# One program of two transformer blocks: input product accumulated by model-dimension chunks, first loads in one queue, one bias-row product, negated sliding softmax

## The chip, the cores and the metric

The kernel runs on one core of one Trainium2 chip, as one launch. The metric is the device time of the launch in microseconds (us). Three runs of the kernel before took 1479.36, 1480.1 and 1480.94 us; the median is 1480.1 us.

## The reference, cut to what matters

A first block works on 256 tokens of width 1024 (model dimension D); its output feeds a second block (sparse attention, MLP, compressed and selected attention, MLP). Only the first product of the first block is touched, with the loads ahead of it, the softmax of its sliding attention, and a table of the second block that is made early.

```python
mod = silu(c) @ w_ada + b_ada                  # 6 x 1024 numbers, one vector per launch
shift1, scale1, gate1, shift2, scale2, gate2 = jnp.split(mod, 6, axis=-1)
h = rms_norm(x, g) * (1 + scale1) + shift1
proj = h @ w_in[l]                             # 1024 -> 2320
q_g, k_g, v_g, a_lr, r_g, q_s, k_s, v_s = jnp.split(proj, split_at, axis=-1)
log_a = log_sigmoid(a_lr @ w_gla_alpha + b) / 16
...
sc = q_s k_s - slopes * dist                   # sliding attention, 8 heads, window 128
m = max(max(sc), sink)
p = exp(sc - m);  p = p / (sum(p) + exp(sink - m))
...
bias = rel_bias_2[rel_bucket(dist)]            # second block: one row of 384 values per head
```

## The kernel before, in words

Everything lies with the feature on the partitions: the input `XT` is [128, 8, 256], eight chunks of 128 features by 256 tokens. Five engines run side by side; each instruction waits on semaphores that are written out by hand, so the order on each engine is the order of the code.

**Loads.** Weights come as slots of [128, 1024] float32 (512 KB) into a ring of four (`ring`), loaded by SyncE (SP). A slot is one tile of 128 outputs: its eight 128x128 blocks are the eight chunks of the model dimension. So the first slots' products need all eight chunks of the modulated input. The rows of `w_ada` (48 of 512 KB, one per 128 outputs) come through GpSimd's (POOL's) queue: sixteen at the start (L491), then through the ring `aring` of four (L515). The first ring loads wait in SP for `ada_used` (L454). `cs` (the vector c on all partitions) and `XT` come through ACT's queue; the small tables through SP's (L450).

**Modulation.** VectorE (DVE) multiplies a row of `w_ada` with `cs` and sums it (`modulation`, L2015); rows 2c and 2c+1 give scale and shift of chunk c. ACT squares `XT`, PE sums the squares (L804), ACT takes the root, DVE the inverse, PE spreads it over the partitions (L809), DVE scales each chunk (L2030), ACT applies scale and shift (`h_chunks`).

**Bias row.** Between the spread and the first use of a chunk stand eight products of 32x384 (L816), one per head, each with the head's column spread over 128 partitions (`relb_all`, L2022); ACT copies each out, and later stores [128, 8, 384] to DRAM (L1559), which the second block reads with a shifted stride.

**First product.** PE makes the narrow gate product (16 outputs, L822), then slots 0 to 17 of `w_in`, each with `project` (L632) or `project_tokens` (L644), into one of two banks `entry(e)`; ACT copies each tile out before the bank is used again. From slot 6 (`EARLY`) the sliding attention runs beside the slots, its 20 steps spread over 11 slots (`BESIDE`, `steps_after`): at an even step s PE makes the scores of units s and s+1 (L835), transposes s-4 and s-3 (L845), and multiplies s-6 and s-5 with the values (L857). Scores have two banks, so those of unit w wait until DVE has taken unit w-2's.

**DVE in the attention.** `attend("swa", ...)` does per unit: a copy of the sink (L2086), distance times slope plus score (L2087), the maximum (L1981), then for the unit before the reciprocal (L1986) and the norm (L1992), then `swa_filler(i)`: one row of `w_ada` (i < 12) and from i = 8 a `gla_product`. Ahead of it stand six rows and the decay chain of the gated linear attention (L2047 to L2066), which needs ACT's `zln`. After the last unit PE makes the scores of the gated attention (L888), which wait for all `gla_product`s (`gla_ops`), then slot 17, and at L927 the sum for the next norm. Then come the output product, the retrieval of experts (256 gathers) and the second block.

## Time and profile before

| | us |
|---|---|
| median of three runs | 1480.1 |
| the three runs | 1479.36, 1480.1, 1480.94 |
| span of the profiled execution | 1480.7 |
| PE busy in it | 1311.9 (89%) |
| DVE busy | 933.9 (63%) |
| ACT busy | 655.4 (44%) |
| POOL busy | 390.6 (26%) |
| PE starts its first weight slot | 38.7 |
| last slot of the first product done | 119.15 |
| first gather of experts issued | 177.36 |

The page gives no whole time for the profiled execution beside its span of 1480.7 us; that span lies inside the range of the three runs and 0.6 us above their median. Starts are us from the span's start. "x16" beside a product of eight matmuls is right: a float32 matmul runs as two passes, and each is an instruction. The granted clock is the profile's record of TensorE's clock, 1.00 for 2.4 GHz.

### The profile page before, as it was taken

What the parts mean: (1) busy time and instruction counts of PE and PEld (TensorE: products, weight loads), DVE (VectorE), ACT (ScalarE), POOL (GpSimd) and SP (SyncE); (2) the same over time, 40 slices, a digit from 0 to 9 for tenths busy, and PEclk for the clock granted to TensorE, in tenths of its full rate; (3) what the DMA queues carried; (4) which work ended last, traced back from release to release, by engine and by line L of the source; (5) the groups of instructions that cost most, each with busy time, mean ns of one, the idle gap of its engine ahead of it and who ended that gap; (6) DMA issues with size and microseconds to landing.
All of it is one profiled execution on the core that took longest, in us unless ns stands there. A gap on an engine that the chain in (4) does not pass through costs nothing.

```text
span 1480.7 us, 21207 instructions
## 1 busy us (share of the span) xinstructions
PE 1311.9 (89%) x6932; PEld 936.0 (63%) x6932; DVE 933.9 (63%) x2248; ACT 655.4 (44%) x1801; POOL 390.6 (26%) x432
## 2 busy tenths in 40 slices
PE   6999979888988777878777887999999998999998
PEld 3889934444443222333222476999998987899897
DVE  6678586766667667667754555655556635655555
ACT  3434434344343333333333335545455248544554
POOL 4111144444544444444444142200001005100000
PEclk9999999999999999999999998999999999999999
DMA  8875599999999999999999621665556630445554
GB/s 332 333 254 200 182 422 420 421 421 421 421 421 422 421 422 421 422 421 422 421 422 421 268 89 37 234 219 182 182 182 238 196 102 14 157 149 188 187 185 144
DMA packets 81341, 422.51 MB, mean 285 GB/s; under 512 B 10144, under 2 KB 11472, under 8 KB 48368
## 3 DMA queue, kind: packets, MB, share of 16 engines
q0 software_dynamic: 46656, 303.71, 50.1%
q1 hardware_dynamic: 33280, 114.68, 23.3%
q10 hardware_dynamic: 1328, 3.15, 0.6%
q8 instruction: 42, 0.69, 0.2%
q14 instruction: 35, 0.29, 0.1%
HBM read 418.88 MB, written 2.62 MB: 285 GB/s over the span
## 4 chain that ended last, share of the span: by engine, by line
PE 55%; DMA 27%; DVE 8%; ACT 5%; issue 2%; POOL 1%; DVEq 0%; ACTq 0%; SPq 0%; POOLq 0%
DMA big<-in_experts,R 26%; PE pacc L1136 8%; PE pu L663 6%; PE pu L664 6%; PE pu L665 6%; PE pu L632 3%; DVE big L2380 3%; PE pu L644 2%; PE pacc L663 2%; PE pacc L664 2%; PE pacc L665 2%; PE pacc L720 2%; PE pacc L722 2%; PE pacc L721 2%; ACT L1455 1%
## 5 line engine op out<-in xcount | busy, mean ns | idle before, releaser
L1136 PE MATMUL pacc<-big,early_l 128*128 128x512 f32 x1024 | 492.7, 622 | 119.5 <-ACT early_l L1455 119.2
L1136 PEld LDWEIGHTS pacc<-big,early_l 128*128 128x128 f32 x1024 | 188.1, 195 | 408.4 <-issue 406.1
L2380 DVE CUSTOM_DVE_ANT_0 big<-big,early_h 128x1024 f32<-128x1024 f32 x256 | 311.8, 1224 | 204.9 <-DMA big<-in_experts,R 203.8
L535 POOL DMA_INDIRECT big<-in_experts,R x256 | 288.1, 1125 | 378.7 <-PE pacc L1136 334.3
L436 DVE TENSOR_TENSOR ring_lo<-ring,ring_hi 128x512 fp32r<-128x512 f32 x328 | 214.7, 696 | 195.0 <-ACT ring_hi L429 194.9
L429 ACT ACTIVATE ring_hi<-ring 128x512 fp32r<-128x512 f32 x328 | 187.6, 620 | 123.5 <-PE pu L665 49.4
L1455 ACT ACTIVATE R<-R 128x1 f32<-128x1 f32 x256 | 51.6, 202 | 322.3 <-DVE R L2380 322.1
L663 PE MATMUL pu<-X2h,ring_hi 128*128 128x256 f32 x512 | 146.2, 286 | 3.2 <-DVE big L2497 3.2
L665 PE MATMUL pu<-X2h,ring_lo 128*128 128x256 f32 x512 | 145.6, 284 | 0.0
L664 PE MATMUL pu<-X2l,ring_hi 128*128 128x256 f32 x512 | 145.4, 284 | 0.0
L663 PEld LDWEIGHTS pu<-X2h,ring_hi 128*128 128x128 f32 x512 | 98.9, 193 | 4.2 <-DVE big L2497 3.6
L664 PEld LDWEIGHTS pu<-X2l,ring_hi 128*128 128x128 f32 x512 | 98.9, 193 | 0.3
L1455 ACT ACTIVATE early_l<-early_l,R 128x128 f32<-128x128 f32 x256 | 98.9, 386 | 0.1
L665 PEld LDWEIGHTS pu<-X2h,ring_lo 128*128 128x128 f32 x512 | 98.8, 193 | 0.0
L1455 ACT ACTIVATE early_l<-ident,tk 128x128 f32<-128x128 f32 x256 | 98.6, 386 | 0.0
L663 PE MATMUL pu<-Xh,ring_hi 128*128 128x256 f32 x288 | 86.5, 300 | 7.5 <-DVE Xl L1950 3.2
L664 PE MATMUL pu<-Xl,ring_hi 128*128 128x256 f32 x288 | 82.9, 288 | 0.0
L665 PE MATMUL pu<-Xh,ring_lo 128*128 128x256 f32 x288 | 82.7, 287 | 0.0
L663 PE MATMUL pacc<-act_h,ring_hi 128*128 128x256 f32 x256 | 72.2, 282 | 0.4 <-DVE ring_lo L436 0.3
L664 PE MATMUL pacc<-act_l,ring_hi 128*128 128x256 f32 x256 | 72.0, 281 | 0.0
L665 PE MATMUL pacc<-act_h,ring_lo 128*128 128x256 f32 x256 | 72.0, 281 | 0.0
L1455 ACT ACTIVATE big<-big 128x256 f32<-128x256 f32 (+3 forms) x74 | 34.1, 466 | 78.5 <-DVE big L2497 78.0
(408 smaller groups left out, 2097.4 us busy)
## 6 DMA issues: line engine op xcount, KB each, us to landing
ring<-in_weights SPq DMA_DIRECT2D x216, 512.0 KB, 3.5
big<-in_ada POOLq DMA_DIRECT2D x40, 512.0 KB, 6.3
big<-in_w POOLq DMA_DIRECT2D x12, 512.0 KB, 7.1
big<-in_experts,R POOLq DMA_INDIRECT x256, 20.0
bias_row<-big ACTq DMA_DIRECT2D x1, 1536.0 KB, 19.8
XT<-in_xT ACTq DMA_DIRECT2D x1, 1024.0 KB, 8.2
scr<-in_ada POOLq DMA_DIRECT2D x2, 512.0 KB, 12.3
tk<-in_ada POOLq DMA_DIRECT2D x2, 512.0 KB, 14.0
```

What stands on the lines that cost most here:

```text
L429: nc.scalar.activation(ring_hi[:, n % 2, half], ring[:, n % RING, half], ACT.Copy).then_inc(s["split_hi"], 1)
L436: api.tensor_tensor(ring_lo[:, n % RING, half], ring[:, n % RING, half], ring_hi[:, n % 2, half], ALU.subtract).then_inc(s["split_lo"], 1)
L535: pool.indirect_dma_start(out=pair_rows[:, m % PAIR_SLOTS, :], out_offset=None, in_=experts_d, in_offset=bass.IndirectOffsetOnAxis(ap=expe ...
L632: last = mm(entry(e), slot(n)[:, c * P:(c + 1) * P], rhs[:, c, :], start=(c == 0), stop=(c == C - 1))
L644: last = mm(entry(e)[:, tt * P:(tt + 1) * P], lhs[:, c, tt * P:(tt + 1) * P], slot(n)[:, c * P:(c + 1) * P], start=(c == 0), stop=(c == C ...
L663: mm(out, ring_hi[:, n % 2, w], xh, start=start, stop=False, skip_group_check=True)
L664: mm(out, ring_hi[:, n % 2, w], xl, start=False, stop=False, skip_group_check=True)
L665: return mm(out, ring_lo[:, n % RING, w], xh, start=False, stop=stop, skip_group_check=True)
L720: mm(out, xh[:, rows], ring_hi[:, n % 2, w], start=False, stop=False, skip_group_check=True)
L1136: last = mm(paccf[:, tt * D + half * 512:tt * D + (half + 1) * 512], diagonal[:, m % 16, :], pair_rows[:, m % PAIR_SLOTS, D + half * 512:D ...
L1455: return nc.scalar.activation(out, in_, func, **k)
L2380: v.tensor_tensor_reduce(out=pair_rows[:, m % PAIR_SLOTS, 0:D], in0=pair_rows[:, m % PAIR_SLOTS, 0:D], in1=h2_rows[:, u % TT, :], scale=1. ...
```

## The change: what it does

1. **Slots by chunk.** The first eight slots now hold, for chunk c of the model dimension, its 128 rows by 1024 outputs (sliding q, k, v and gated q). PE takes chunk c as soon as `h_chunks` says so: the narrow product's share, seven matmuls of 256 tokens and two of 128, all accumulating in `pacc`. `log_decay` (before L901) stands inside the last chunk. ACT copies the eight tiles out after chunk 7. `EARLY, BESIDE` become 8, 9: the same 20 steps beside nine slots.
2. **Loads.** SP's queue issues `cs`, `XT` in two halves, then pairs of `w_ada` rows (1 MB each) in turn with the slots. The small tables move to POOL's and ACT's queues.
3. **Bias row.** One product of 8x384 (`relb` itself is the stationary operand), one copy, and a store whose source repeats each of eight partitions 128 times. ACT's wait for it moves ahead of the attention.
4. **Softmax.** ACT makes eight tables slope x distance; DVE makes (table + score) negated and its minimum in one instruction, takes the minimum with the negated sink, and Exp runs with scale -1.
5. **Order.** The decay chain moves from before the attention into fillers 0 to 5, its exponentials (`decay_exps`) behind slots 10, 11 and 12 on ACT; fillers 6 to 16 take eleven rows, and the `gla_product`s move from fillers 8 to 14 to fillers 11 to 16 (two in the last); five rows follow instead of four.
6. **Start of PE.** `full_array(24)` runs 24 matmuls of zeros ahead of everything; ACT loads the Silu table early.

```diff
-EARLY, BESIDE = 6, 11
+EARLY, BESIDE = 8, 9
+EXPS_AFTER = 10
...
+            sp.dma_start(cs, c_d.partition_broadcast(P)).then_inc(s["c_loaded"], 16)
+            for half, sem in enumerate(("x_loaded", "x_late_loaded")):
+                sp.dma_start(XT[:, 4 * half:4 * half + 4, :], xT_d[:, 4 * half:4 * half + 4, :]).then_inc(s[sem], 16)
+            for c in range(RING):
+                pair_load(c)
+                ring_load(c)
+            pair_load(4)
+            pair_load(5)
+            sp.wait_ge(s["slots_used"], 1)
+            ring_load(4)
+            pair_load(6)
+            sp.wait_ge(s["slots_used"], 2)
+            ring_load(5)
+            pair_load(7)
+            for c in range(6, C):
+                sp.wait_ge(s["slots_used"], c + 1 - RING)
+                ring_load(c)
...
             pe.wait_ge(s["casts_made"], 1)
+            full_array(24, pu[:, 1, 0:T])
+            pe.wait_ge(s["cols_loaded"], 16 * 3)
+            mm(pu[0:NH, 0, 0:BROW], relb[0:NB, 0:NH], oneh[0:NB, :], start=True, stop=True).then_inc(s["row_psum"], 1)
...
-            for h in range(NH):
-                if h >= 2:
-                    pe.wait_ge(s["row_copied"], h - 1)
-                mm(row_bank(h)[:, 0:BROW], relb_all[0:NB, h, :], oneh[0:NB, :], start=True, stop=True)\
-                    .then_inc(s["row_psum"], 1)
...
             for c in range(C):
                 pe.wait_ge(s["h_chunks"], c + 1)
+                last = mm(pn[0:16, 0:T], walr[:, c, :], HTf[:, c, :], start=(c == 0), stop=(c == C - 1))
+                if c == C - 1:
+                    last.then_inc(s["narrow_psum"], 1)
+                wait_slot(c)
+                w = slot(c)
+                for j in range(7):
+                    last = mm(pacc[:, j, :], w[:, j * P:(j + 1) * P], HTf[:, c, :], start=(c == 0 and j % 2 == 0),
+                              stop=(c == C - 1), skip_group_check=True)
+                    if c == C - 1 and j == 4:
+                        log_decay()
+                for tt in range(TT):
+                    last = mm(pacc[:, 7, tt * P:(tt + 1) * P], HTf[:, c, tt * P:(tt + 1) * P], w[:, 7 * P:C * P], start=False,
+                              stop=(c == C - 1), skip_group_check=True)
+                last.then_inc(s["slots_used"], 1)
...
+            act.dma_start(row_dram, bass.AP(tensor=row.tensor, offset=row.offset, ap=[list(row.ap[0]), [0, P], [1, BROW]]))\
+                .then_inc(s["row_stored"], 16)
+            act.wait_ge(s["consts_made"], 1)
+            for h in range(SH):
+                f(swa_table[:, h, :], ndist, ACT.Copy, scale=2.0 ** (-8.0 * (h + 1) / SH))
...
+            modulation(0, 2)
             dve.wait_ge(s["roots"], NORM["n1"])
             v.reciprocal(R[:, 0:TT], R[:, 0:TT]).then_inc(s["inverses"], 1)
+            modulation(2, 2)
             dve.wait_ge(s["spreads"], 1)
+            normed_chunk(0)
+            normed_chunk(1)
+            for c in range(2, C):
+                modulation(2 * c, 2)
+                normed_chunk(c)
...
             def swa_filler(i):
+                if i < 6:
+                    decay_part(i)
+                else:
+                    modulation(2 * C + i, 1)
+                if 11 <= i:
+                    gla_product(i - 11)
+                if i == 16:
+                    gla_product(i - 10)
```

PE from its start. In each row "pu", "pm", "pn" and "pacc" are banks in PSUM, "big" holds most tables and the modulated input, "ring" the weight slots. Before:

```order
L804 MATMUL pn<-ones,sq 128x1 x16
L809 MATMUL pm<-ident,R 128x128 x2
L816 MATMUL pacc<-big 128x384 x8
L822 MATMUL pm<-big 16x256 x8
L632 MATMUL pu<-big,ring 128x256 x8
L901 MATMUL pn<-big 16x256 x2
```

Now, to the end of chunk 1 (chunks 2 to 7 repeat it, the last with `log_decay` inside):

```order
L814 MATMUL pu<-zeros 128x256 x24
L819 MATMUL pu<-big 8x384
L824 MATMUL pn<-ones,sq 128x1 x16
L830 MATMUL pm<-ident,R 128x128 x2
L844 MATMUL pn<-big 16x256
L850 MATMUL pacc<-big,ring 128x256 x7
L855 MATMUL pacc<-ring,big 128x128 x2
```

The eight bias-row products (L816) have left the way to the first slot; one (L819) stands ahead of the sums, and the weight slot is read within the chunk.

ACT behind the last chunk, now ("stats" holds the softmax's maxima and sums):

```order
L1478 ACTIVATE big<-pn 16x256
L1478 ACTIVATE big<-pu,cols 128x256 x2
L1478 ACTIVATE big<-pacc 128x256 x8
L1478 ACTIVATE big<-big 128x512
L1478 ACT_TABLE_LOAD
L1478 ACTIVATE big<-big 128x512
L1478 ACT_TABLE_LOAD
L1478 ACTIVATE big<-big,ones 128x512
L1478 ACTIVATE big<-pu 128x256
L1478 ACT_TABLE_LOAD
L1478 ACTIVATE big,stats<-big,stats 128x129 x2
```

Before, the same table loads stood beside slots 1 and 2; the eight copies out of `pacc` now stand ahead of them, and the first softmax exponential behind them.

DVE, one late unit of the attention with its filler. Before:

```order
L2086 COPY big<-sinks 128x1
L2087 SCALAR_TENSOR_TENSOR big<-big,pn 128x256
L1981 TENSOR_REDUCE stats<-big 128x1
L1986 RECIPROCAL stats<-stats 128x1
L1992 TENSOR_SCALAR big<-big,stats 128x256
L2015 ISA big,mod<-big 128x1024
L2015 ISA mod 128x1
L2079 TENSOR_TENSOR big<-big 128x512
```

Now:

```order
L2124 ISA big,stats<-pn,sq 128x256
L2124 ISA stats 128x1
L2012 TENSOR_TENSOR stats<-stats,big 128x1
L2017 RECIPROCAL stats<-stats 128x1
L2023 TENSOR_SCALAR big<-big,stats 128x256
L2045 ISA big,mod<-big 128x1024
L2045 ISA mod 128x1
L2118 TENSOR_TENSOR big<-big 128x512
```

The row and the product of the filler are kept; the copy and the 257-wide reduction have become the second output of one instruction and a minimum of one column.

## Rows read from the trace of the kernel before

**Rows 1.** Busy time by stretch: us, each engine (instructions), granted clock, DMA share, GB/s.

```profile
0.00:10.00 10.00, 0.00 (x0) 0.00 (x0) 1.50 (x7) 2.71 (x3) 8.72 (x20) 1.00 0.79 265
10.00:20.00 10.00, 7.68 (x35) 7.65 (x36) 6.00 (x10) 3.08 (x3) 6.59 (x12) 1.00 1.05 390
38.60:61.00 22.40, 22.40 (x118) 19.63 (x118) 14.20 (x22) 7.57 (x13) 3.18 (x6) 1.00 0.98 373
61.00:120.00 59.00, 58.33 (x492) 48.36 (x492) 43.77 (x126) 27.07 (x87) 7.43 (x14) 1.00 0.69 243
```

**Rows 2.** The chain of waits, 0 to 70 us: start us, us, what.

```profile
11.68 6.97 PE pn L804 x32
...
20.48 10.55 PE pacc L816 x16
...
32.17 6.53 PE pm L822 x16
38.70 3.65 PE pu L632 x16
...
60.99 3.46 PE pu L632 x16
```

**Rows 3.** PE's groups by form, whole span: xcount, busy us, mean ns, idle before.

```profile
L804 PE MATMUL pn<-ones,sq 128*128 128x1 f32 x32 | 7.0, 352 | 11.7 <-ACT sq L1455 11.7
L1211 PE MATMUL pn<-ones,sq 128*128 128x1 f32 x16 | 1.8, 245 | 0.0
```

**Rows 4.** DVE in order of time: a pair of rows, the scaled chunks, the decay chain.

```profile
20.18 1.22 DVE L2015 CUSTOM_DVE_ANT_0 scr<-scr,big 128x1024 f32<-128x1024 f32 x1
21.33 3.22 DVE L2030 SCALAR_TENSOR_TENSOR big<-XT,cols,pm 128x256 f32<-128x256 f32 x8
...
51.56 0.69 DVE L2047 SCALAR_TENSOR_TENSOR big<-big 128x512 f32<-128x512 f32 x1
...
57.33 1.23 DVE L2066 TENSOR_SCALAR big<-big 128x2048 f32<-128x2048 f32 x1
```

**Rows 5.** ACT in order of time, from the first copy to the chain `zab` to `zln`.

```profile
34.73 0.60 ACT L1455 ACTIVATE big<-big,mod 128x256 f32<-128x256 f32 x1 [0.25 <-DVE mod L2039]
...
44.76 0.63 ACT L1455 ACTIVATE big<-big 128x512 f32<-128x512 f32 x1 [0.47 <-ACT big L1455]
...
48.64 0.72 ACT L1455 ACTIVATE big<-big,ones 128x512 f32<-128x512 f32 x1
```

**Rows 6.** DVE in order of time: starts of attention units (small, then large).

```profile
68.97 0.15 DVE L2086 COPY big<-sinks 128x1 f32<-128x1 f32 x1
...
71.09 0.15 DVE L2086 COPY big<-sinks 128x1 f32<-128x1 f32 x1
...
95.11 0.14 DVE L2086 COPY big<-sinks 128x1 f32<-128x1 f32 x1
...
97.56 0.69 DVE L2079 TENSOR_TENSOR big<-big 128x512 f32<-128x512 f32 x1
98.16 0.14 DVE L2086 COPY big<-sinks 128x1 f32<-128x1 f32 x1
```

**Rows 7.** PE in order of time: end of the attention to the norm's sum.

```profile
111.10 0.23 PE L888 MATMUL pm<-big 64*64 64x16 f32 x2
...
115.59 3.72 PE L632 MATMUL pu<-big,ring 128*128 128x256 f32 x16
119.15 1.89 PE L927 MATMUL pacc<-sq,ones 128*128 128x256 f32 x8
```

**Rows 8.** DMA issues of the first 60 us: KB each, median us to landing.

```profile
bias_row<-big ACTq DMA_DIRECT2D x1, 1536.0 KB, 19.8
```

**Rows 9.** Busy time by stretch, the start of the gathers; columns as in group 1.

```profile
192.00:196.00 4.00, 2.56 (x4) 0.75 (x3) 3.83 (x15) 0.79 (x3) 1.15 (x2) 0.50 1.01 423
```

**Rows 10.** PE in order of time at that place, and at the clock's fall.

```profile
186.44 1.95 PE L1136 MATMUL pacc<-big,early_l 128*128 128x512 f32 x4 [0.67 <-ACT early_l L1455]
191.06 3.12 PE L1136 MATMUL pacc<-big,early_l 128*128 128x512 f32 x4 [2.67 <-ACT early_l L1455]
```

More of the change, by code:

```diff
@@ L797, in attend, with full_array @@
                     one(step)
+            def full_array(count, out):
+                for _k in range(count):
+                    mm(out, zeros[:, 0:P], zeros[:, :], start=True, stop=True)
             pe.wait_ge(s["casts_made"], 1)
-            pe.wait_ge(s["squares"], SQUARED["n1"])
-            for tt in range(TT):
-                for c in range(C):
-                    last = mm(pn[:, tt:tt + 1], sq[:, c, tt * P:(tt + 1) * P], ones[:, 0:1], start=(c == 0), stop=(c == C - 1))
+            full_array(24, pu[:, 1, 0:T])
+            pe.wait_ge(s["cols_loaded"], 16 * 3)
+            mm(pu[0:NH, 0, 0:BROW], relb[0:NB, 0:NH], oneh[0:NB, :], start=True, stop=True).then_inc(s["row_psum"], 1)
+            for c in range(C):
+                if c % 4 == 0:
+                    pe.wait_ge(s["squares"], SQUARED["n1"] - 1 + c // 4)
+                for tt in range(TT):
+                    last = mm(pn[:, tt:tt + 1], sq[:, c, tt * P:(tt + 1) * P], ones[:, 0:1], start=(c == 0 and tt == 0),
+                              stop=(c == C - 1), skip_group_check=True)
             last.then_inc(s["sums"], 1)
@@ L916, in _ @@
             swa_step(swa_steps)
-            def full_array(count, out):
-                for _k in range(count):
-                    mm(out, zeros[:, 0:P], zeros[:, :], start=True, stop=True)
             def swa_sums():
@@ L2026, in _ @@
             v.reciprocal(R[:, 0:TT], R[:, 0:TT]).then_inc(s["inverses"], 1)
-            modulation(4, 2)
+            modulation(2, 2)
             dve.wait_ge(s["spreads"], 1)
-            for c in range(C):
-                last = v.scalar_tensor_tensor(HTf[:, c, :], XT[:, c, :], column("n1", c), pm[:, 0:T], ALU.mult, ALU.mult)
-            last.then_inc(s["xn_ready"], 1)
-            for c in range(3):
-                dve.wait_ge(s["ada_used"], 6)
-                v.tensor_tensor(mod[:, 2 * c:2 * c + 2], mod[:, 2 * c:2 * c + 2], first[:, 2 * c:2 * c + 2], ALU.add)\
-                    .then_inc(s["h_scaled"], 1)
@@ L2036, in _ @@
[L2036 removed]
+            normed_chunk(0)
+            normed_chunk(1)
+            for c in range(2, C):
                 modulation(2 * c, 2)
[L2038 to L2041 removed]
+                normed_chunk(c)
+            dve.wait_ge(s["h_scaled"], C)
@@ L2042, in _ @@
             v.memset(stats[:, 0:1], 0.0).then_inc(s["normed"], 1)
+            dve.wait_ge(s["small_loaded"], 16 * 4)
+            for half in range(2):
+                v.tensor_scalar(strided(Ssw[:, half, P:P + 1], [[2 * 264, 4], [P, 2]]), strided(sinks[:, 4 * half:4 * half + 1], [[1, 4], [0, 2]]),
+                                -1.0, None, ALU.mult)
             modulation(2 * C, 6)
-            dve.wait_ge(s["la_parts"], 1)
-            step(v.scalar_tensor_tensor(la, zb, 0.0, zln, ALU.min, ALU.subtract))
```

266 lines of the change are left out of this document (127 added, 139 removed).

## The prediction

> **What bounds the kernel now.** I read the busy time by stretch first, then the chain of waits, then each engine in order of time. The reader is to see in [rows 1] that PE is busy throughout from 38.6 to 61 us and for 58.33 of the next 59, DVE for 43.77 of those 59. So until slot 17 ends at 119.15 [rows 7] the kernel is bound by PE, and time can be won there only where PE has less to do or starts earlier. Behind it stand the output product and the gathers; they start when the data are there, so what is won ahead of them should move them as a whole.
>
> The start is where PE does little of use. It idles 11.7 us until ACT has squared the input [rows 3]; then by [rows 2] it sums squares for 6.97, makes the bias row for 10.55, the narrow product for 6.53, and enters the first weight slot at 38.70; a slot takes 3.65. Slot 5 ends and slot 6 begins at 60.99. All of this start runs slowly: a one-column matmul takes 352 ns there and 245 ns in the same form later [rows 3], 0.218 us against about 0.11 from start to start. The granted clock reads 1.00 in these stretches [rows 1], but the durations are those of its lower level, 1.2 GHz. What that level looks like where it is recorded, in [rows 9, 10]: 0.50 granted at 192 to 196 us, after PE had idled 2.67, and four passes take 3.12 us where they took 1.95.
>
> **The change part by part.**
>
> *Loads.* Ahead of pair 1 now go `cs` 0.52, `XT` 1.05, pairs 0 and 1 at 1.05 each, slot 0 at 0.52 and about 0.3 MB of tables: 4.5 MB. The queues moved 265 GB/s in the first 10 us and 390 in the next [rows 1]: 2.65 MB by 10 us, the other 1.85 MB in 4.7, so pair 1 is there at 14.7. DVE takes two rows (1.15 each from start to start) [rows 4] to 17.0, adds the bias (0.16 with the gap) and scales the chunk (3.22 / 8 = 0.40) to 17.6; ACT takes 0.60 [rows 5] and some 0.3 of handing over: chunk 0 is ready at **18.5**. The root of the norm is not later: the sum's 6.97 at the low level, or half of it, starts on half of `XT` at about 8 and is done by 15. ACT's eight tables (some 3 us, beside that) end near 17. Cover for these is thin, about 1 us.
>
> *Chunks.* One chunk is eight tiles' worth of work, 3.65, and an eighth of a narrow product that streams the same 256 columns, 3.65 / 8 = 0.46: 4.11. Eight are 32.9, the two decay products inside about 1.1. How long the low level lasts is not shown by any row for such a mix: between nothing (slot 0 ran at full pace from its first matmul, after 6.5 us of narrow product) and all eight chunks (32.9 more). I take 3, near the lower end, because the nearest row is the slot's. End: 18.5 + 32.9 + 1.1 + 3 = **55.5**. Before, the same eight slots would have ended at 60.99 + 2 x 3.65 = 68.3. That is **12.8 us** for PE: 10.55 from the bias rows, the rest from the earlier start.
>
> *Do the loads keep up?* Up to slot 7 the queue carries 0.52 + 1.05 + 8 x 1.57 = 14.2 MB, with tables 14.5, and the store of the bias row, 1.57 MB, runs beside it. At 390 GB/s beyond 10 us: 10 + 11.85 / 0.39 = 40.4 without the store, 44.4 with it spread over all engines. PE needs slot 7 at 55.5 - 1.1 - 4.1 = 50.3, and its DVE and ACT work fits between. So the loads are hidden, by 6 us. The one unshown price is the store's: before, it took 19.8 us to land beside others [rows 8], from 128 partitions; now it reads eight. If it used half the engines, its 1.57 MB would hold those for 8.0 us instead of 4.0, slot 7 would land at 48.4, and 2 us of cover would be left; if it stayed in one place for its 19.8, slot 7 would come at 60.
> The Trainium skill ("DMA: Bandwidth & Descriptors", in "Why a DMA increments its semaphore by 16 and not by 1") says that a DMA runs on the largest number of engines up to 16 that divides both patterns' slowest dimension, which for eight partitions is eight engines. By that the 48.4 holds and the sum stays; by an even spread, 44.4.
>
> *Attention.* Where it starts, DVE is the later engine. ACT's copies of eight tiles (0.3 each) end 2.4 after the chunks, the chain to `zln` takes 48.64 + 0.72 - 44.76 = 4.6 [rows 5]: DVE can start the decay at 62.5. From there DVE works without a gap. A small unit with a row took 71.09 - 68.97 = 2.12, so 0.97 without; a large one with row and product 98.16 - 95.11 = 3.05, its product 98.16 - 97.56 = 0.60 of that [rows 6]. The minimum that comes with the sum costs at small units what the reduction cost; at large ones I take 0.1 off. The decay chain is 58.56 - 51.56 = 7.0 [rows 4]. Sum: decay 7.0, five small units without a row 4.9, two with 4.2, three large with a row 2.35 each, 7.1, five with row and product 14.8, the last with two products and no new logits 2.9: 40.9, and `gla_ops` at 103.4. PE alone would be there at: 55.5, nine slots 32.9, attention about 11 = 99.4. So the attention becomes bound by DVE, by 4 us, and part of the gain is given back. From the first L888 to the end of slot 17 it was 119.15 - 111.10 = 8.05 [rows 7]: now 111.5. I add nothing for single waits of PE, since DVE's sum runs on through them.
> **Gain at that point: 119.15 - 111.5 = 7.6 us.**
>
> *Behind it.* DVE has five rows where it had four, then the mask, two rows and a half slot; by the same rows it is done about when the root of the norm arrives, 2.4 after slot 17. Bound: 0 to 1. Taken: 0. ACT's wait for the store is covered: stored before 45, wanted at 62.
>
> **Sum.** 1480.7 - 7.6 = 1473.1 of span; the median stood 0.6 below the span, so **1472.5 us**.
>
> **The rivals.**
> - *PE paces all of it.* The zeros keep the clock up and DVE slips fewer waits than its pitches say: 3 us of low level go, and 1 to 4 of DVE's lateness. For it: the first slot's full pace. Against: 40.9 of DVE work in 44 us of PE's. 1466 to 1469, say 1467.
> - *The loads or the start bind.* Store and pairs share engines, a small table in POOL's queue comes late (it holds all chunks), the chunks end 4 later: 1476.5. For it: in the trace ahead such tables landed 16 us after issue. Against: they were then queued beside a full POOL queue.
> - *The attention gives all of it back.* Steps 8 and 10 now stand in one slot, and ACT's copy for unit 2 waits there for a transpose behind the next slot; PE waits for DVE twice more. Its price is 2 to 3 us for each of two or three places: 1479.
> - *Slower: the clock stays at 1.2 GHz through the chunks.* Each chunk then costs 8.2, twice the pace of [rows 2]. Two more slow chunks than the 3 us stand for use up the gain; with all eight slow PE leaves them at 18.5 + 65.8 + 1.1 = 85.4, 30 later than forecast, and the whole is 30 - 7.6 = 22 slower: 1502. For it: 24 us of PE work ahead of slot 0 (6.97 + 10.55 + 6.53) ran at that level although PE was hardly idle. Against: those were one-column, 32-row and 16-column matmuls; the full slot behind them ran at full pace. The Trainium skill ("TensorE: Matmul & The Clock Gate", Part 1) has the throttled clock as the default and activity as what lifts it, which speaks against the whole rival, not against a slow beginning.
> - *It does not do what it says*: the gain ahead is lost before the gathers, because the output product waits for `w_ada` rows that start later. 1480.
>
> **How the numbers follow.** Forecast 0.50, PE paces all 0.16, loads or start 0.16, attention gives back 0.08, clock 0.06, no effect 0.04. What a measurement of this kernel can tell from no change is 0.2%, 3.0 us. Faster: the forecast, the first rival, most of the second (0.14) and a bit of the third (0.04): 0.84. Within: 0.02 of the second, 0.02 of the third and the last's 0.04, 0.08. Slower: the clock's 0.06 and the third's other 0.02, 0.08. The range leaves out the slow clock and most of the attention's worst, and reaches from PE pacing everything, 1465, to the loads binding with 2 us more, 1478.
>
> **What would show it.** Right: the first chunk's product starts at 18 to 19 us, the eighth ends at 55 to 56, DVE's idle time between 63 and 103 is under 2 us, slot 17 ends at 111 to 112, the first gather is issued at 169 to 170. Wrong: single passes of L850 at twice their length beyond the first chunk or two; PE waiting on `in_weights` or on ACT's chunks; L888 starting much before or after 103; or a gain at slot 17 that is gone at the first gather.

## The result, and the profile after

The changed kernel takes 1487.44 us (median of four runs, 1485.7 to 1488.58) where the kernel before takes 1479.85 beside it: a ratio of 1.0053, 95% interval 1.0039 to 1.0067. It is **slower by 0.5%**, 15 us from the forecast and outside its range.

The span of the profiled execution is 1484.1, 3.4 us above that of before; its own time, 1485.7, is the fastest of the four. A time lies 1.6 above its span, in the runs of the kernel before too (1478.53 and 1476.9, for one). So the profiled execution of before took about 1482.3 and not 1480.7: it stood 2.5 above the median of its runs, and this one 1.7 below: 3.4 + 2.5 + 1.7 is the 7.6 of the medians.

Four places tell where the 3.4 come from:

| us | before | after | forecast |
|---|---|---|---|
| ninth slot (slot 8) begins | 68.3 (worked out from [rows 2], without the attention's steps between the slots) | 61.93 | 55.5 |
| slot 17 ends | 119.15 | 119.94 | 111.5 |
| first gather issued | 177.36 | 183.25 | 169.7 |
| from there to the end of the span | 1303.3 | 1300.9 | 1303.4 |

So 6.4 us are won by the ninth slot, all of it and 0.8 more is given back by slot 17, and 5.1 more are lost between slot 17 and the first gather. Behind the first gather, where the code is the same, this execution is 2.5 shorter, which is within what single executions differ by. PE of the changed kernel in order of time (start us, us, what; in brackets the idle time before it and what ended it):

```profile
9.46 0.81 PE L819 MATMUL pu<-big 32*8 32x384 f32 x2 [2.35 <-DMA big<-in_bucket_onehot]
10.20 4.99 PE L824 MATMUL pn<-ones,sq 128*128 128x1 f32 x26
...
21.04 1.01 PE L844 MATMUL pn<-big 128*16 128x256 f32 x2 [2.74 <-ACT big L1478]
...
55.49 4.04 PE L850 MATMUL pacc<-big,ring 128*128 128x256 f32 x10 [2.73 <-DMA ring<-in_weights]
...
61.93 3.62 PE L643 MATMUL pu<-big,ring 128*128 128x256 f32 x16
...
112.16 0.23 PE L922 MATMUL pm<-big 64*64 64x16 f32 x2 [0.73 <-DVE big L2118]
...
116.38 3.72 PE L643 MATMUL pu<-big,ring 128*128 128x256 f32 x16
...
119.94 1.89 PE L950 MATMUL pacc<-sq,ones 128*128 128x256 f32 x8
129.57 2.55 PE L987 MATMUL pacc<-big 64*128 64x64 f32 x24 [2.50 <-DVE big L2167]
```

The first chunk starts 2.5 us later than forecast: the sums (L824) wait behind the bias-row product, and that for its table, and then PE waits for ACT's chunk. The last slot of the chunks is waited for. At the end the gated scores come at 112.16 where [rows 7] have 111.10. The wait of 2.50 at 129.57 was 0.43 in the kernel before, at the same product:

```profile
126.72 1.83 PE L964 MATMUL pacc<-big 64*128 64x64 f32 x24 [0.43 <-DVE big L2122]
```

DVE of the changed kernel in order of time:

```profile
54.38 1.23 DVE L2045 CUSTOM_DVE_ANT_0 big<-big 128x1024 f32<-128x1024 f32 x1 [9.19 <-DMA big<-in_ada]
...
68.96 0.69 DVE L2086 SCALAR_TENSOR_TENSOR big<-big 128x512 f32<-128x512 f32 x1 [2.15 <-ACT big L1478]
...
98.44 0.16 DVE L2017 RECIPROCAL stats<-stats 128x1 f32<-128x1 f32 x1 [1.44 <-ACT big L1478]
...
117.65 1.23 DVE L2045 CUSTOM_DVE_ANT_0 big<-big 128x1024 f32<-128x1024 f32 x1 [2.11 <-DMA big<-in_ada]
...
124.44 1.75 DVE L2156 RECIPROCAL R<-R 128x256 f32<-128x256 f32 x1
```

DVE stood 9.19 us for a row whose load had been issued at 38.59. That wait cost nothing by itself, since the rows were done before ACT's `zln` was there: DVE began the decay chain at 68.96 (forecast 62.5), 7.0 behind the chunks as forecast. It waits for ACT within the attention, then again for rows, and makes the inverse of the next norm 4.50 after slot 17. In the kernel before it came at 121.59, 2.44 after.

Busy time by stretch, columns as in [rows 1], and the DMA queues from 38 to 62 us (packets, MB, share of 16 engines) with the loads issued there:

```profile
10.00:20.00 10.00, 7.67 (x37) 7.12 (x36) 5.58 (x13) 5.12 (x11) 0.00 (x0) 0.55 1.00 416
20.00:30.00 10.00, 8.96 (x34) 6.59 (x35) 7.14 (x14) 2.59 (x6) 0.00 (x0) 0.77 1.02 420
...
50.00:60.00 10.00, 7.26 (x28) 5.39 (x27) 2.83 (x5) 0.37 (x1) 1.05 (x2) 0.83 0.73 267
...
130.00:140.00 10.00, 10.00 (x71) 9.88 (x70) 6.18 (x15) 5.46 (x7) 1.06 (x2) 0.66 0.39 125
```

```profile
q0 software_dynamic: 813, 2.99, 35.3%
q1 hardware_dynamic: 769, 3.01, 32.5%
q10 hardware_dynamic: 531, 0.80, 15.8%
...
big<-in_ada POOLq DMA_DIRECT2D x7, 512.0 KB, 15.8
ring<-in_weights SPq DMA_DIRECT2D x4, 512.0 KB, 13.2
```

q10 is the store of the bias row. It was issued at 16.52, and half of its 1.57 MB (0.80) is still moved after 38 us. Its last packets start between 57 and 58 us, so it took about 41 us. Slots issued from 38 to 62 us take 13.2 us to land and rows 15.8; with the store from 128 partitions (store16, below) both take under 7 in the same stretch. At 50 to 60 us the DMA share is 0.73 at 267 GB/s while PE and DVE wait for loads. Before, the same number of bytes left 128 partitions and landed in 19.8 us [rows 8].

### The profile page after: what moved, and what is told of

Same layout as the page of the kernel before. It is cut to its first block, busy times and chain, and to the rows that moved or that the text cites. A ratio compares the mean times of both kernels' runs of the same rounds, so it can differ in the third digit from the quotient of the medians.

```text
span 1484.1 us, 21200 instructions
## 1 busy us (share of the span) xinstructions
PE 1306.4 (88%) x6942; PEld 934.6 (63%) x6942; DVE 930.5 (63%) x2249; ACT 654.6 (44%) x1805; POOL 381.8 (26%) x420
## 4 chain that ended last, share of the span: by engine, by line
PE 51%; DMA 29%; DVE 10%; ACT 6%; issue 3%; POOL 1%; ACTq 0%; DVEq 0%; POOLq 0%; SPq 0%
DMA big<-in_experts,R 26%; PE pacc L1159 7%; PE pu L674 6%; PE pu L675 6%; PE pu L676 6%; DVE big L2425 3%; PE pacc L731 2%; PE pacc L732 2%; PE pacc L733 2%; PE pacc L674 2%; PE pacc L675 2%; PE pacc L676 2%; PE pu L655 2%; DMA ring<-in_weights 2%; ACT L1478 2%
## 5 line engine op out<-in xcount | busy, mean ns | idle before, releaser
L423 ACT ACTIVATE ring_hi<-ring 128x512 fp32r<-128x512 f32 x328 | 187.6, 620 | 123.6 <-PE pu L676 49.4
```

Of the source, the lines that this page charges most:

```text
L423: nc.scalar.activation(ring_hi[:, n % 2, half], ring[:, n % RING, half], ACT.Copy).then_inc(s["split_hi"], 1)
```

## The experiments

Each kernel is compared with the kernel before in runs on the same chip. "Way" is the time from the end of slot 17 to the first gather, in the profiled execution: 58.2 before, 63.3 after. Two kernels of the table differ clear of noise only where their intervals do not overlap.

| kernel | median us | ratio, 95% interval | slot 17 ends | way |
|---|---|---|---|---|
| before | 1479.4 to 1479.9 | 1 | 119.15 | 58.2 |
| after | 1487.4 | 1.0053 (1.0039 to 1.0067) | 119.9 | 63.3 |
| store16 | 1483.5 | 1.0022 (1.0011 to 1.0033) | 119.0 | 61.9 |
| store_late | 1493.5 | 1.0094 (1.0077 to 1.0111) | 116.9 | 74.1 |
| row_behind | 1484.6 | 1.0029 (1.0015 to 1.0043) | 120.9 | 62.0 |
| before_one_row | 1481.2 | 1.0011 (1.0001 to 1.002) | 120.8 | 58.2 |
| rows_ahead | 1479.9 | 1.0001 (0.9992 to 1.001) | 121.0 | 58.2 |
| start_first | 1479.4 | 0.9998 (0.9989 to 1.0007) | 115.8 | 61.6 |
| start_and_rows | 1481.9 | 1.0015 (1.0007 to 1.0024) | 121.5 | 58.2 |
| rows_early | 1481.2 | 1.0011 (0.9999 to 1.0023) | 118.4 | 58.2 |
| rows_in_gap | 1476.3 | 0.9971 (0.9962 to 0.9981) | 114.9 | 58.2 |
| exps_alone | 1477.5 | 0.9988 (0.9979 to 0.9997) | 112.2 | 64.3 |
| exps_first | 1472.3 | 0.9945 (0.9931 to 0.9958) | 113.7 | 58.2 |
| after_rows_exps | 1484.2 | 1.0029 (1.0018 to 1.004) | 123.6 | 58.2 |
| more_zeros | 1472.3 | 0.9953 (0.9939 to 0.9967) | 114.8 | 58.2 |

### The store (store16, store_late)

store16 is the changed kernel with a product of 128 columns and the store from 128 partitions:

```diff
-            mm(pu[0:NH, 0, 0:BROW], relb[0:NB, 0:NH], oneh[0:NB, :], start=True, stop=True).then_inc(s["row_psum"], 1)
+            pe.wait_ge(s["casts_made"], 2)
+            mm(pu[:, 0, 0:BROW], relb_all[0:NB, :], oneh[0:NB, :], start=True, stop=True).then_inc(s["row_psum"], 1)
...
-            act.dma_start(row_dram, bass.AP(tensor=row.tensor, offset=row.offset, ap=[list(row.ap[0]), [0, P], [1, BROW]]))\
+            row = brow[:, 0, 0:1]
+            act.dma_start(row_dram.rearrange("h (q r) n -> (h q) r n", q=16),
+                          bass.AP(tensor=row.tensor, offset=row.offset, ap=[list(row.ap[0]), [0, NH], [1, BROW]]))\
```

> The changed kernel with one edit: the bias-row product has 128 stationary columns (each head sixteen times), so the store reads 128 partitions and not eight. Theory A (the eight-partition store holds half of the DMA engines for over 40 us, and slot 7 and the next rows of w_ada are late behind it): slot 7 is there before PE wants it at about 53, the chunks end at 57 to 59 instead of 62.1, the six rows end before 62 instead of 66.3, slot 17 ends 4 to 6 earlier, time 1480 to 1483. Theory B (the volume on the queues is too much, POOL's rows and SP's slots take turns, the store's shape does not matter): slot 7 still lands at 54 to 56, time within 1 of the changed kernel's 1487.4. Theory C (the attention, bound by DVE, is what loses the time): chunks earlier, but slot 17 at 119 to 120 as before.

It is 4.0 us faster than the changed kernel, and the intervals do not overlap. The queues of store16 from 16 to 44 us, then its page's row of the store, then DVE:

```profile
q1 hardware_dynamic: 1695, 9.29, 80.0%
q10 hardware_dynamic: 1040, 1.57, 14.9%
```

```profile
bias_row<-big ACTq DMA_DIRECT2D x1, 1536.0 KB, 23.7
```

```profile
63.88 0.29 DVE L2129 CUSTOM_DVE_ANT_0 big<-pm,sq 128x128 f32<-128x128 f32 x1 [5.08 <-PE pn L871]
...
66.73 0.69 DVE L2091 SCALAR_TENSOR_TENSOR big<-big 128x512 f32<-128x512 f32 x1 [2.36 <-ACT big L1480]
```

The whole store is out after 23.7 us, no slot is waited for, and slot 8 begins at 59.69 instead of 61.93, although chunk 0 starts 1.0 later (22.02). But slot 17 ends only 0.9 earlier, and the way stays long: the profiled executions show 2.3 of the 4.0 ahead of the gathers. DVE now idles 5.08 and 2.36 ahead of the attention and is the late engine in it.

store_late leaves the store on eight partitions and issues it behind the attention; ACT's wait for it moves behind the output product's first tiles.

```diff
             act.wait_ge(s["att_out"], OUTNO[SPAN["swa"][1] - 1] + 1)
             squares(os_, sq[:, 0:4, :])
...
+            act.dma_start(row_dram, bass.AP(tensor=row.tensor, offset=row.offset, ap=[list(row.ap[0]), [0, P], [1, BROW]]))\
+                .then_inc(s["row_stored"], 16)
```

> The changed kernel with the same eight-partition store issued behind the sliding attention (about 115 us) instead of at 16.5. Theory A: the head is as in store16 or 1 us better, chunks end at 56 to 58, slot 17 4 to 6 us earlier than in the changed kernel, 1480 to 1483 unless the store now delays the slots and rows behind 115 us. Theory B: chunks end 1 us earlier at most, 1486 to 1487. If the store's shape costs the loads wherever it stands, loads between 115 and 160 land late and part of the gain is lost there.

Slot 17 ends 3 us earlier than in the changed kernel, and the way grows from 63.3 to 74.1. The store's packets run from about 118 us to between 149 and 150. DVE and PE of store_late in that time:

```profile
144.68 1.22 DVE L2187 CUSTOM_DVE_ANT_0 big<-big 128x1024 f32<-128x1024 f32 x1 [11.87 <-DMA big<-in_ada]
```

```profile
147.23 2.07 PE L1031 MATMUL pm<-ident,R 128*128 128x128 f32 x8 [6.39 <-DVE R L2197]
```

A row is waited for 11.87 us, and PE then for DVE 6.39. (DVE also waits 4.11 for a row at 116.64; that is not the store's, since its packets had not begun, and exps_alone below has the same wait without it.) So at both of the places where it was tried the store held up loads that ran beside it.

Its own queue shows that it moves more slowly. First store16 from 30 to 38 us, then store_late from 120 to 130:

```profile
q10 hardware_dynamic: 592, 0.89, 29.4%
```

```profile
q10 hardware_dynamic: 324, 0.50, 44.7%
```

From 128 partitions the store moves 0.89 MB in 8 us, 111 GB/s, and a packet takes 64 ns (29.4% of 16 engines for 8 us, by 592). From eight it moves 50 GB/s with far fewer loads beside it, and a packet takes 221 ns. In the changed kernel the packets up to 38 us took as little as in store16 (501 packets, 9.3% of 16 engines for 22 us, 65 ns each), but came about half as fast, 249 from 20 to 30 us against 434. Why a packet out of eight partitions can take three times as long, no run shows.

### The bias rows (row_behind, before_one_row)

row_behind is store16 with the product behind the spread, and ACT's root ahead of the row's copy (the copy moves likewise).

```diff
-            mm(pu[:, 0, 0:BROW], relb_all[0:NB, :], oneh[0:NB, :], start=True, stop=True).then_inc(s["row_psum"], 1)
             for c in range(C):
                 if c % 4 == 0:
...
             last.then_inc(s["spreads"], 1)
...
+            mm(pu[:, 0, 0:BROW], relb_all[0:NB, :], oneh[0:NB, :], start=True, stop=True).then_inc(s["row_psum"], 1)
```

> store16 and one more edit: the bias-row product stands behind the spread of the norm, so the sums of squares no longer wait for the table of buckets that landed at 9.4. If that wait made chunk 0 late (21.0 instead of the forecast 18.5): the root comes 1.5 to 2 us earlier, chunk 0's product starts at 19 to 20, the rest moves with it, 1 to 2 us less than store16. If DVE's pair 1 or ACT's tables hold chunk 0 anyway: less than 0.5 us.

The sums and the spread came 1.9 us earlier than in store16 (16.73 against 18.65), but chunk 0 later:

```profile
23.90 1.01 PE L846 MATMUL pn<-big 128*16 128x256 f32 x2 [4.40 <-ACT big L1480]
```

ACT's copy, store and eight tables still stood ahead of its chunk 0. Its time is that of store16 within noise, where 1 to 2 us less or 0.5 less had been expected: the miss shows that the start is a chain over ACT, not PE's.

before_one_row is the kernel before with one product of 128 columns instead of eight products, one copy, and the store of store16.

```diff
-            for h in range(NH):
-                if h >= 2:
-                    pe.wait_ge(s["row_copied"], h - 1)
-                mm(row_bank(h)[:, 0:BROW], relb_all[0:NB, h, :], oneh[0:NB, :], start=True, stop=True)\
-                    .then_inc(s["row_psum"], 1)
+            mm(row_bank(0)[:, 0:BROW], relb_all[0:NB, :], oneh[0:NB, :], start=True, stop=True).then_inc(s["row_psum"], 1)
```

> The kernel before with one edit: one bias-row product of 128 columns in place of the eight of 32x384. My prediction put 10.55 of the 12.8 us at the chunks to these products. If PE's work was the limit ahead of slot 0: slot 0 starts at 28 to 30 instead of 38.7 and the time falls by about 9. Rival: slots by output tile need all eight chunks, and the last chunk was ready only at 37.8, since the rows of w_ada land and DVE takes them until 37; then slot 0 starts at 38 to 39 and the time is the same within 0.2%.

It wins nothing (1.0011). PE of before_one_row:

```profile
20.22 1.64 PE L813 MATMUL pacc<-big 32*128 32x384 f32 x2
25.27 3.38 PE L818 MATMUL pm<-big 128*16 128x256 f32 x8 [3.41 <-ACT big L1451]
...
37.67 1.03 PE L818 MATMUL pm<-big 128*16 128x256 f32 x2 [1.45 <-ACT big L1451]
38.64 5.34 PE L632 MATMUL pu<-big,ring 128*128 128x256 f32 x16
```

The bias rows shrink from the 10.55 of [rows 2] to 1.64, and the first slot starts at 38.64 as before (38.63 in the same view of the kernel before). PE waits chunk by chunk for ACT, which waits for DVE's rows of `w_ada`. The slot then takes 5.34 where it took 3.72 (its row in the kernel before), and slot 17 ends 1.6 later: after these waits its passes are slow, so the bias rows had at least kept PE's pace.

### Rows ahead or behind, and the start (rows_ahead, start_first, start_and_rows, rows_early)

```diff
-            modulation(2 * C, 6)
+            modulation(2 * C, 10)
...
-                else:
-                    modulation(2 * C + i, 1)
+                elif i < 15:
+                    modulation(2 * C + 4 + i, 1)
...
-            modulation(2 * C + 17, 5)
+            modulation(2 * C + 19, 3)
```

> The kernel is store16 (1483.5 us; slot 17 ends at 119.0, first gather at 180.9) with ten instead of six rows of w_ada between the chunks and the attention, nine instead of eleven in it, three instead of five behind it. There DVE waited 5.1 us for the first score and 2.4 for zln. Theory (the attention is bound by DVE and the norm behind it by the rows): DVE leaves 2 x 1.15 us of rows out of the attention, so slot 17 ends at 116.5 to 117.5; the inverse of the next norm comes 2.5 behind it instead of 4.6, and the first gather at 175 to 177: 1477 to 1479 us. Rival 1 (the loads set it: rows 22 to 25 land after 63): the attention starts 1 to 3 us later and slot 17 stays at 119, only the tail of 2 us is won: 1481. Rival 2 (PE's own work sets the end): slot 17 at 119, nothing won behind: 1483 to 1484.

One half of the theory came, the way is 58.2 again; the other did not, slot 17 is late, as in rival 1 and by 2 us more. DVE of rows_ahead:

```profile
67.59 1.22 DVE L2048 CUSTOM_DVE_ANT_0 big<-big 128x1024 f32<-128x1024 f32 x1 [1.11 <-DMA big<-in_ada]
...
123.40 1.75 DVE L2161 RECIPROCAL R<-R 128x256 f32<-128x256 f32 x1 [1.54 <-ACT R L1480]
```

The tenth row starts at 67.59, 3.7 us after the first scores were there in store16. The inverse again comes 2.44 behind slot 17 and waits for ACT, no longer for rows. Net gain 3.6 us in the median.

start_first takes the chain over ACT apart on store16: sums first, the product behind the spread, ACT's copy, store and tables behind chunk 0, and on DVE chunk 0 ahead of rows 2 and 3.

```diff
-            modulation(2, 2)
             dve.wait_ge(s["spreads"], 1)
             normed_chunk(0)
+            modulation(2, 2)
             normed_chunk(1)
...
             for c in range(C):
                 act.wait_ge(s["h_scaled"], c + 1)
...
+                if c == 0:
+                    act.wait_ge(s["row_psum"], 1)
...
+                if c in (1, 2):
+                    for h in range(4 * c - 4, 4 * c):
```

> The kernel is store16 with an earlier start: sums of squares ahead of everything but the zeros, the bias-row product behind the spread, ACT's copy, store and eight tables behind the first scaled chunk, and on DVE chunk 0 ahead of rows 2 and 3. Chunk 0 starts at 18 to 19 us instead of 22.0. Theory (DVE and the loads bind behind the head): the chunks end at 57 to 59 instead of 59.7, for pairs 4 to 7 land when they did; slot 17 ends at 118 to 119, time 1481.5 to 1483.5. Rival (PE's head start passes to the end): chunks end at 56, slot 17 at 115.5, 1480. Another rival: the store, issued 2 us later, and the tables between chunks delay ACT's chunks 1 and 2, nothing is won at the chunks' end.

Chunk 0 starts at 18.77, slot 8 at 56.47, slot 17 ends at 115.8: the rival (the head start passes to the end) had it right to 0.6 us, and the theory that DVE and the loads hold it up was wrong. The median falls by 4.1. The way is still 61.6.

start_and_rows is both edits at once; rows_early adds to it the early issue of four rows in POOL's queue.

> Both changes, start_first and rows_ahead, on store16. If DVE and rows bind, the gain of rows_ahead (5 to 6 us against store16) comes again and start_first adds up to 1.5: 1475 to 1478 us, slot 17 at 115 to 117. If the loads bind, the two together are no better than the better one alone.

```diff
+            for k in range(ARING):
+                pool.wait_ge(s["ada_used"], 9 + k // 2)
+                pool.dma_start(aring[:, k, :], ada_d[k, :, :]).then_inc(ada_full[k], 16)
-            with pool.Fori(2 * C // ARING, MOD_EARLY // ARING) as g:
+            with pool.Fori(2 * C // ARING + 1, MOD_EARLY // ARING) as g:
```

> start_and_rows with rows 16 to 19 issued from 9 used rows on (about 27 us) instead of from 13 (38.6). If the late landing of rows 22 to 25 holds the attention's start, it is gone: DVE is done with ten rows before 63, 1 to 2 us better than start_and_rows, 1474 to 1476. If instead these rows take their place in the DMA engines from pairs and slots that are wanted first, pairs 5 to 7 land 1 to 2 us later, chunks end later, and nothing or a loss of 1 us comes of it.

The two together are no better than either (2.4 us worse in the median than start_first alone, 2.0 than rows_ahead, where the intervals overlap): ten rows ahead of the attention end where the loads let them (the tenth starts at 67.00), so slot 17 ends at 121.5 and the early start is lost. With rows 16 to 19 issued earlier the tenth starts at 65.83 and slot 17 ends at 118.4, but the last pair is waited for 4.32 us instead of 1.83, and the slot behind it 0.75. Order among loads gives time to one and takes it from another.

### Filling gaps instead (rows_in_gap, exps_first, exps_alone)

```diff
+                if i == 0:
+                    modulation(2 * C + 6, 2)
                 if i < 6:
                     decay_part(i)
                 else:
-                    modulation(2 * C + i, 1)
+                    modulation(2 * C + 2 + i, 1)
...
-            modulation(2 * C + 17, 5)
+            modulation(2 * C + 19, 3)
```

> start_first (slot 17 ends at 115.8, first gather at 177.4) with two rows of w_ada put into the attention's first filler, where DVE waited 2.36 us for zln, eleven in fillers 6 to 16 as before, and three instead of five behind. Theory: they fill that gap, slot 17 stays at 116 to 116.5, and the way from there to the first gather falls from 61.6 to 58.2 as in rows_ahead: gather at 174.5, time 1476 to 1477. Rival: rows 22 and 23 land at 61 to 63 (row 21 was used at 58.8 only) and DVE waits for them; slot 17 at 117.5, gather at 175.9, 1478.

The theory holds in the time and in the way, 58.2. The two rows nearly fit into the 2.36 us in which DVE waited for `zln`: the decay chain starts at 64.64 instead of 63.51, and slot 17 still ends 0.9 earlier, as DVE's later waits for ACT sum to 3.3 us instead of 5.1.

exps_first adds one reordering in ACT's attention step:

```diff
                 def one(st):
 
+                    if later and st < u1:
+                        exps(st)
                     if u0 <= st - 3 < u1:
                         copies(st - 3)
                     if u0 <= st - 5 < u1:
                         outs(st - 5)
-                    if st < u1:
+                    if not later and st < u1:
                         exps(st)
```

> rows_in_gap, and in ACT's attention steps the exponential stands ahead of the copies out of PSUM that wait for PE's transposes. In the traces so far DVE waits 0.3 to 1.45 us at four or five units for that exponential, some 3.8 in all, because ACT stands in a copy. Theory (DVE's chain sets the end of the attention, its waits on ACT with it): slot 17 ends 2.5 to 3.8 earlier than in rows_in_gap, at 113, time 1473 to 1474. Rival (PE is the engine that DVE and ACT follow): slot 17 less than 1 earlier.

What it cures, first in start_first (ACT, then DVE):

```profile
86.08 0.43 ACT L1481 ACTIVATE big<-pacc 128x128 f32<-128x128 f32 x2 [2.73 <-PE pacc L894]
86.41 0.50 ACT L1481 ACTIVATE big<-big,stats 128x257 f32<-128x257 f32 x1
```

```profile
85.55 0.16 DVE L2018 TENSOR_TENSOR stats<-stats,big 128x1 f32<-128x1 f32 x1
87.03 0.16 DVE L2023 RECIPROCAL stats<-stats 128x1 f32<-128x1 f32 x1 [1.33 <-ACT big L1481]
```

DVE has the maximum at 85.71; ACT, idle for 2.73, stands in a copy that waits for PE's transposes and makes the exponential at 86.41. In exps_first, DVE at the same unit:

```profile
84.34 0.16 DVE L2020 TENSOR_TENSOR stats<-stats,big 128x1 f32<-128x1 f32 x1
84.42 0.15 DVE L2025 RECIPROCAL stats<-stats 128x1 f32<-128x1 f32 x1
```

No wait is left there. The gain is 4.0 us in the median; in the profiled execution slot 17 ends 1.2 earlier, less than the 2.5 expected. The trace shows what took the rest in this execution:

```profile
91.25 0.42 DVE L2134 CUSTOM_DVE_ANT_0 big<-pm,sq 128x256 f32<-128x256 f32 x1 [2.28 <-PE pn L872]
```

PE had waited 1.95 us for DVE at 82.28, and its slot behind that ran at a granted clock of 0.50 to 88 us and took 5.8 us, so that DVE in turn waits for the scores. In exps_alone (next) PE waits the same 1.95, the clock is back at 1.00 by 86 us, the slot takes 4.3, and DVE waits 0.78.

exps_alone is the same reordering on start_first, its rows untouched.

> start_first with the exponentials ahead of the copies and its rows as they were. If both theories hold, slot 17 ends near 113 but the rows behind it come no earlier, so that the way to the first gather grows from 61.6 to 63 or 64: gather at 176 to 177, time within 1.5 us of start_first. If the rows behind did not matter, the full 3 us arrive: 1476.5.

Slot 17 ends at 112.2, the earliest of all, and the way is the longest but one, 64.3: rows are waited for 4.01 us there. Of 3.6 us won at slot 17 against start_first, the median keeps 1.9, and the intervals overlap. As expected, an earlier attention is worth its time only with the rows behind it in place: the rows are worth 3.1 us without the exponentials (rows_in_gap against start_first), 5.2 with them (exps_first against exps_alone); the 2 us between these two lie within the noise.

**exps_first is faster than both kernels**: 0.9945 of the kernel before, 7.5 us in the median, 1472.3.

### Do the causes add? Is it the clock? (after_rows_exps, more_zeros)

after_rows_exps puts the edits of rows_in_gap and exps_first on the changed kernel as it is.

> The changed kernel itself (its eight-partition store and its start as they are) with the two late cures only: two rows in the first filler and three behind the attention, exponentials ahead of the copies. Theory (four causes that add: store, start, rows behind, exponentials, worth 4.0, 4.1, 3.2 and 4.0 us one after the other): 1487.4 - 7.2 = 1480, slot 17 at about 117, way from there to the first gather 58.2. Rival (they only pay once the head is early; with slot 7 late, rows 22 and 23 land late as well): 1483 to 1485, slot 17 at 119 or later.

The rival: 1484.2, a gain of 3.2 instead of 7.2. Its profiled execution shows the store at its worst. Busy time by stretch, then PE, then DVE of after_rows_exps:

```profile
30.00:40.00 10.00, 10.00 (x49) 7.98 (x48) 5.31 (x12) 1.20 (x2) 0.00 (x0) 1.00 0.79 188
40.00:50.00 10.00, 5.84 (x29) 4.20 (x27) 0.00 (x0) 0.00 (x0) 0.00 (x0) 1.00 0.80 237
50.00:60.00 10.00, 7.01 (x25) 5.49 (x26) 6.17 (x16) 1.20 (x2) 2.16 (x4) 0.83 0.82 297
```

```profile
44.85 3.29 PE L850 MATMUL pacc<-big,ring 128*128 128x256 f32 x14 [3.27 <-DMA ring<-in_weights]
52.99 4.98 PE L850 MATMUL pacc<-big,ring 128*128 128x256 f32 x14 [3.87 <-DMA ring<-in_weights]
```

```profile
50.83 1.23 DVE L2047 CUSTOM_DVE_ANT_0 big<-big 128x1024 f32<-128x1024 f32 x1 [15.29 <-DMA big<-in_ada_first]
```

Up to 60 us this program is the changed one, yet slots are waited for 7.1 us instead of 2.73 and a pair for 15.29; 188 GB/s are moved at 30 to 40 us where after has 388. So the eight-partition store cost a different amount in each of these two executions. That does not explain the spread of the times as a whole: the runs of row_behind, with the store from 128 partitions, reach from 1480.4 to 1489.0. The way is 58.2 all the same.

more_zeros is exps_first with more products of zeros.

```diff
-            full_array(24, pu[:, 1, 0:T])
+            full_array(34, pu[:, 1, 0:T])
...
             last.then_inc(s["sums"], 1)
+            full_array(6, pu[:, 1, 0:T])
```

> exps_first with 34 instead of 24 products of zeros at the start and six behind the sums of squares, so that PE idles neither from 7.1 to 9.1 nor from 15.1 to 16.5 us. If idle time there is what lets the clock fall, the sums take 3.5 us instead of 6 and chunk 0 4.2 instead of 5.9, and the chunks end 2 to 4 earlier where the loads allow it: 1470 to 1472. If one-column products let it fall whatever stands around them, nothing changes, or the zeros cost up to 1 us: 1472 to 1473.5.

The median is unchanged. Stretches of exps_first, then of more_zeros:

```profile
10.00:20.00 10.00, 8.42 (x34) 6.27 (x33) 4.85 (x12) 3.69 (x5) 0.00 (x0) 0.53 1.00 417
20.00:30.00 10.00, 10.00 (x40) 7.90 (x39) 6.96 (x16) 4.25 (x11) 0.00 (x0) 0.79 1.02 419
```

```profile
10.00:20.00 10.00, 9.67 (x40) 6.81 (x41) 5.41 (x13) 3.69 (x5) 0.00 (x0) 0.59 1.01 414
20.00:30.00 10.00, 10.00 (x44) 7.85 (x43) 6.30 (x14) 4.25 (x11) 0.00 (x0) 0.90 1.03 419
```

The granted clock is a little higher (0.59 for 0.53, 0.90 for 0.79), chunk 0 starts 0.7 us earlier and the ninth slot 1.5 (54.87), and nothing comes of it: DVE then waits 1.91 us for a row instead of 0.28 and starts the decay chain at 63.75 instead of 63.59. The zeros at the start still ended at 7.17, since they took less time each; the gap to the sums stayed, and whether a start without any gap would keep the clock is open.

## Why the prediction was wrong

The span came out 11.0 us above the forecast 1473.1. (The forecast took the median to lie 0.6 below the span of before; as it moved that median by the 7.6 of the gain, its time does not hang on this.) By slot 17 it was 8.4: 6.5 because DVE's sum began late behind late chunks, 2.2 in the sum itself, with 0.3 back in the last slot. The chunks ended 6.4 late: 2.5 from the start of chunk 0, 2.7 from the wait for a slot, the rest in the chunks themselves. The way to the first gather, forecast as unchanged, added 5.1, the largest single miss, and 2.5 came back behind it.

**"12.8 us for PE: 10.55 from the bias rows": the reason failed.** before_one_row takes these products away and wins nothing. The chain of waits had charged the time to PE because PE was busy; the last of the chunks it went on to was not ready before 37.67 without them. What is left as the gain at the head is that slots no longer need all eight chunks; no run parts it from the new order of the loads. The size came out nearly right in the end: with its faults cured the ninth slot begins at 56.34 (exps_first) against 68.3.

**Chunk 0 at 18.5: 2.5 too early.** I set the bias-row product at nothing without asking when its table lands (the product starts at 9.46), and had ACT's tables end at 17 beside the chain; they ended at 20.4 and stood in it. start_first reached 18.77.

**"Three slow microseconds": about right.** Chunk 0 took 5.9 instead of 4.2, the chunk behind the slot wait ran slowly as well, and every other chunk took 4.20 (forecast 4.11). The clock rival did not occur.

**"The loads are hidden, by 6 us": the step that failed first.** I took 8.0 us of half the engines for the store. It lasted from 16.5 to about 57.5, 41 us. A store of that length was named in the forecast only as an outside case (19.8 us in one place, slot 7 at 60). The 8.0 gives the store its engines alone and at full rate. The runs show neither: store_late moved it at 50 GB/s, 31 us with few loads beside it. [rows 8] had spoken against 8.0 as well: from 128 partitions it took 19.8 us beside loads, five times its bytes over 390 GB/s, and half the engines, as I assumed them, would make that 39.6, an estimate. Slot 7 was used from 55.49 on, after a wait of 2.73. The Trainium skill's rule ("DMA: Bandwidth & Descriptors", "Why a DMA increments its semaphore by 16 and not by 1") gives the number of engines; the trace fits a few engines lagging behind (share 0.73, 267 GB/s, loads waiting), but no view here counts them, and the estimate that I hung on the rule, bytes over bandwidth of half the engines, was far too low. I also left out POOL's rows 16 to 19, issued from 38.59 on beside it; they run in store16 too, where no slot is waited for.

**"40.9 us of DVE, and nothing for single waits": 2.2 short.** From 68.96 to 112.1 it is 43.1. Five waits for ACT's exponentials, 0.31 to 1.44 each, sum to 4.1 and more than cover it; the start of the sum was late by 6.5, from the steps above. The claim that DVE bounds the attention was right, and so was hanging its start 7.0 behind the chunks: start_first passes on 3.2 of 3.2 us. DVE had waited for ACT in the kernel before too, 5.3 us in five waits, but there PE set the pace; the single units that I measured in [rows 6] hold none of these waits.

**"Behind it: taken 0, bound 0 to 1": measured 5.1.** The rows behind the attention go through a ring of four, whose loads are issued when a row is used and take 5.3 us to land; so the fourth and fifth of them were waited for (2.11 and 0.25 us), and that made the inverse come 2.1 later than before. (The kernel before waited for two rows there as well, 0.85 and 1.28, but had one row less and 0.51 us to spare.) PE then idled 2.50 and its clock fell (0.66 at 130 to 140 us; 1.00 in exps_first). The 2.1 us became 5.1. In every kernel with three rows behind, the way is 58.2.

**The attention "gives all back"** had a chance of 0.08 and named ACT's copy for unit 2, which waits for a transpose. That was the mechanism, with DVE waiting behind it at five units rather than two or three; its price is 4.0 us in the median. The range failed since it took these faults as alternatives. They came together: store 4.0, start 4.1, rows 3.1, exponentials 4.0, each measured on top of the last. They do not add in another order (after_rows_exps gets 3.2 for the last two).

What stays open: the up to 4.5 us by which single executions differ behind the gathers (1299.4 to 1303.9 from the first gather to the end over all kernels, with the same code), the clock at the start, and what the slots by chunk, the order of the loads and the negated softmax are worth one by one.

## What to carry to other kernels

Work that stands on the chain of waits may only be filling time until its successor's input is there; before it is priced as a gain, look at when that input is ready. A transfer out of few partitions is not cheap because it is small: here it held up loads beside it at both places tried, by an amount that varied. Its length is better taken from how long such a transfer took beside loads than from its bytes over the bandwidth, and is best read in the share of its queue late in its life. When a chain over three engines is moved, check in each queue what stands ahead of the one instruction that the others wait for, and give a wait's gap to work that needs no new load.

## What the runs showed of the hardware

- 1.57 MB stored from eight partitions took about 41 us beside loads (16.5 to between 57 and 58 us, in the changed kernel); the same bytes from 128 partitions landed in 19.2 to 28.7 us, and PE waited at most 0.75 us for a slot beside them. Slots issued from 38 to 62 us landed in 13.2 us beside the former, in 6.8 in store16.
- Packets of that store took 64 ns from 128 partitions (store16, 30 to 38 us) and 221 ns from eight (store_late, 120 to 130 us), where it moved 50 GB/s.
- The same program up to 60 us waited 2.7 us for slots in one execution and 7.1 in another.
- A wait of PE of 2.5 us was followed by a granted clock of 0.66 in the next stretch, and a delay of 2.1 us on DVE grew to 5.1. After equal waits of 1.95 us the slot behind took 5.8 us in one execution (exps_first) and 4.3 in another (exps_alone).
- Filling idle time with products of zeros raised the granted clock from 0.53 to 0.59 at 10 to 20 us and from 0.79 to 0.90 at 20 to 30.
